# Earlier row turning on SyncE, and one add moved on VectorE, in the expert stage of a two-block transformer kernel

## The chip, the cores and the metric

One core of a Trainium2 chip runs the whole program in one launch. The metric is device time in microseconds. The kernel before took 2484.03 us as the median of three runs (2469.17 to 2486.34).

## The reference

Two transformer blocks over 512 tokens of width 1024: the first with mLSTM and latent attention and a squared-ReLU feed-forward, the second with retention, differential attention and a PEER layer. The change touches only that last layer, a mixture of 16384 single-neuron experts:

```python
def block(xb):                                   # xn: (512, 1024), u and v: (16384, 1024)
    q = (xb @ wq).reshape(t, PEER_HEADS, 2, PEER_DQ // 2)
    s = jnp.einsum('thpd,hpkd->thpk', q, subkeys)
    s_top, i_top = lax.top_k(s, K)
    ...
    e = i1 * N_KEYS + i2                         # 8 heads x 16 picks for each token
    g = jax.nn.softmax(c_top, axis=-1)
    ue = jnp.take(u, e, axis=0)
    ve = jnp.take(v, e, axis=0)
    act = jax.nn.gelu(jnp.einsum('thkd,td->thk', ue, xb), approximate=False)
    return jnp.einsum('thk,thkd->td', (g * act), ve)
```

## The kernel before

**The layer as dense products.** The kernel gathers nothing. It multiplies the tokens by every row of u (an up product), takes the Gelu, multiplies by a gate matrix that is zero for experts not picked, and multiplies by v (a down product) into the output. Each float32 operand is split into a bfloat16 high half and a bfloat16 low half, and each product runs in three passes (high by high, high by low, low by high).

**Groups and steps.** The 16384 experts are 32 groups of 512. The up products and Gelus of groups 0 to 10 (`EARLY` = 11) are done ahead of the stage and stored in HBM as `early_activations`. The stage then has 11 iterations, i = 0 to 10. Each handles one live group, g = 11 + i, and one stored group, i. TensorE (PE) runs, in iteration i: `expert_up(11+i)`, 96 matmuls on the turned rows of u; `whole_down(i)`, 96 matmuls in 8 outputs of 12; and, for i < 10, `seven_down(2i+1)`, 84 matmuls in 14 outputs of 6, the down product of the live group as seven products of half-size blocks. Groups 22 to 31 follow, all live: `expert_up`, then `seven_down` of the group before. I call these nine seven-product steps (steps 22 to 30, each beside `live_hidden` of its own group) the late part. A down product writes its outputs to four banks of PSUM in turn, so output n waits until add n−4 of VectorE has read its bank (`down_bank_free`, semaphore `ex_add`). Line 1735 is the matmul of every down product, line 1991 that of every up product.

**VectorE (DVE).** `live_hidden` handles a live group: for each half (p = 0, 1) the gate multiplies (line 2698), `part_lows` (lines 2741, 2742), `part_adds` (lines 2749 to 2755, five operations that form sums and differences of blocks) and `part_sums_lows` (line 2759), which raises `part_lo_done`. Between the pieces of half 1 stand the adds of the down product that PE runs meanwhile, `add(0)`, `add(1)`, and so on: for i < 11 these are `add_whole` (line 2704), later `add_part` (lines 2712 to 2716). `stored_hidden(i+1)` handles a stored group: for each of four tiles a gate multiply on `gelu_back` (it waits for `gelu_in`, the load of the stored activations), two adds of `seven_down(2i+1)`, a low half (line 2729), two more adds.

**ScalarE (ACT) and GpSimd (POOL)** split the rows of u and v. ACT makes the high halves (`first_blocks`, `half_highs`, `u_high`) in program order, and in iteration i+1 `first_blocks` stands behind the four `stored_tile`s (line 1403), which wait for the gate multiplies of `stored_hidden`. POOL makes the low halves and the sums of blocks: `first_blocks` (lines 925 to 935), `half_lows` (line 911), `u_low` (line 919, the rows of u for the next group, raises `u_split_lo`), `last_blocks`.

**SyncE (SP)** issues the DMAs in program order, in iteration i: gates for step 2i+2 (line 654), v for step 2i+2 (line 640), u for group g+3 (line 640, waits for `u_split_lo`), gates for step 2i+3, the stored activations `load_gelu(i+1)` (line 659, waits for `part_lo_done`, since the buffer holds pieces of `live_hidden` until then), the turning of the rows of group g+1, v for step 2i+3. Turning is `turn_rows(half)`, two DMA transposes from `u_split` to `arena` (line 668) that raise `u_across`. `expert_up(g+1)` waits for it. The transposes of group g+1 overwrite the rows that `expert_up(g)` reads, so they wait for `ex_a`, which PE raises at the end of each of the four tiles of an up product. Only iteration 0 has another order: there the turning stands right behind the load of u.

Of the kernel before, what the change touches and what calls it, by code (L numbers as in the profile page):

```python
# [109 lines left out]
def build(nc, ins, out):  # L110

    ctx = ExitStack()
    with ctx:
# [3 lines left out]
        def sem(name):  # L117
            return ctx.enter_context(nc.semaphore(name))
# [182 lines left out]
        SELECTED, GATED, EARLY, PRE = 25, 16, 11, 12  # L301
# [72 lines left out]
        ex_a, ex_gelu, ex_mul, ex_b, ex_add = (sem(n) for n in ("ex_a", "ex_gelu", "ex_mul", "ex_b", "ex_add"))  # L374
# [37 lines left out]
        def z_width(c):  # L412
            return CW if c < 3 else TAIL
# [95 lines left out]
        def _(sp):  # L509
# [9 lines left out]
            for p, c in enumerate(Z_ORDER):  # L519
                n = z_width(c)  # L520
# [93 lines left out]
            for m in range(1, 15):  # L614
                i, r = divmod(m - 1, 4)
                load, g = ((load_ff2, 2 * i), (load_ff1, 2 * i + 2), (load_ff2, 2 * i + 1), (load_ff1, 2 * i + 3))[r]
                if m == 14:
                    load, g = load_ff2, 7
# [47 lines left out]
            def turn_rows(half):  # L666
                for h in range(2):
                    sp.dma_start_transpose(turned_u[:, h, 2 * half:2 * half + 2, :, :].rearrange("p j k e -> p (j k) e"),  # L668
                                           u_split[:, h, half * 2 * D:(half + 1) * 2 * D]).then_inc(u_across[half], 16)
# [4 lines left out]
            for p in range(SOON, 2 * PRE):  # L674
                pre_pair(p, p < 2 * PRE - 1)
                if p in LATE_LOADS:
                    g = LATE_LOADS.index(p)
# [7 lines left out]
            for n in range(16):  # L685
                store_gates(n)
                if n in (3, 7):
                    g = 10 + n // 4
# [15 lines left out]
            for i in range(EARLY):  # L704
                g = EARLY + i
                sp.wait_ge(ex_mul, 4 * (2 * i) + 4)
                load_gates(2 * i + 2)
                sp.wait_ge(w_lo, S_EX + 2 * i + 2)
                load_v(2 * i + 2)
                if i == 0:  # L710
                    sp.wait_ge(ex_a, 4 * g + 4)
                    load_u(13)
                sp.wait_ge(u_split_lo, i + 1)
                load_u(g + 3)
                if i == 0:
                    for half in range(2):
                        turn_rows(half)
                sp.wait_ge(ex_mul, 4 * (2 * i + 1) + 4)
                load_gates(2 * i + 3)
                if i < EARLY - 1:  # L720
                    sp.wait_ge(part_lo_done, 2 * i + 2)
                    load_gelu(i + 1)
                if i >= 1:
                    sp.wait_ge(ex_a, 4 * g + 4)
                    for half in range(2):
                        turn_rows(half)
                if i < EARLY - 1:
                    sp.wait_ge(v_lo, 7 * i + 7)
                    load_v(2 * i + 3)
            for g in range(2 * EARLY, EX_GROUPS):  # L730
# [1365 lines left out]
        def _(dve):  # L2096
# [138 lines left out]
            for t in range(NT):  # L2235
# [32 lines left out]
                half = A_ROPE // 2  # L2268
# [259 lines left out]
            for i in range(H * NT + 3):  # L2528
# [15 lines left out]
                if i >= 3:  # L2544
                    n = i - 3
# [3 lines left out]
                if 2 <= i <= H * NT + 1:  # L2549
                    n = i - 2  # L2550
# [5 lines left out]
                if 1 <= i <= H * NT:  # L2556

                    n = i - 1
# [203 lines left out]
            def live_hidden(g, s, l, buf, par, copy, gate_loads, add, count):  # L2762

                dve.wait_ge(gates_in[par], gate_loads)
                part_gelu(s, g, par, 0)
                part_gelu(s, g, par, 1)
                part_lows(l, buf, 0)
                part_adds(l, 0, copy)
                part_sums_lows(l, buf, 0)
                part_gelu(s, g, par, 2)  # L2770
                part_gelu(s, g, par, 3)
                add(0)
                part_lows(l, buf, 1)
                add(1)
                add(2)
                part_adds(l, 1, copy)
                add(3)
                add(4)
                part_sums_lows(l, buf, 1)
                for n in range(5, count):  # L2780
                    add(n)

            dve.sem_inc(ex_add, 4)
# [78 lines left out]
```

## Time and profile before

| | us |
|---|---|
| median of three runs | 2484.03 |
| lowest, highest | 2469.17, 2486.34 |
| the profiled execution | 2469.17 |
| its span, first to last instruction | 2467.3 |
| PE busy with matmuls in the span | 2338.8 (95%) |
| DVE, POOL, ACT busy | 1358.8, 1181.8, 915.0 |

The mean granted clock of TensorE is 0.979 of full speed. The stage with the change runs from about 1330 us to 2440 us of the span. A row of a timeline is: start, duration (of the merged run when it holds several), engine, line, operation, out<-in, count, and in brackets the idle time before it and what ended that. For SPq the duration is the time for which SP's queue was held by issuing; the transfer itself lands later.

### The profile page before, as it was taken

The numbers are of one execution on the slowest core, as the hardware profiler recorded it, in microseconds if no ns is written. First come the engines' busy times: TensorE is split into PE (matmuls) and PEld (weight loads), VectorE is DVE, ScalarE is ACT, GpSimd is POOL, SyncE is SP. The second block draws the span as 40 slices with busy tenths as digits, with TensorE's granted clock in tenths as the row PEclk, the third lists the DMA queues.
The fourth block names the chain that finished last, engine by engine and source line by source line (L and its number), as shares of the span: only waits on it lengthen the run. The fifth ranks groups of instructions, "written<-read, shape, count | busy, mean of one in ns | idle before, by whom it ended". The sixth has DMA issues, their size and how long they took to land.

```text
span 2467.3 us, 30009 instructions
## 1 busy us (share of the span) xinstructions
PE 2338.8 (95%) x11557; PEld 1161.4 (47%) x11557; DVE 1358.8 (55%) x2755; ACT 915.0 (37%) x1091; POOL 1181.8 (48%) x544
## 2 busy tenths in 40 slices
PE   7999999999999989998999699999999989999998
PEld 3456554444444545543665244444444434444443
DVE  2658464545416526899994454454544434545455
ACT  3233333333414433111785333333333333434332
POOL 0000446666442456310001566666666666787773
PEclk9999999999999999999999899999999999999999
DMA  6020258989842159644578756666666666666541
GB/s 210 22 82 1 103 175 244 262 241 257 235 137 69 35 169 237 183 152 147 224 300 330 222 153 190 189 188 184 192 188 182 188 173 179 180 181 176 156 116 43
DMA packets 401656, 425.05 MB, mean 172 GB/s; under 512 B 275578, under 2 KB 342270, under 8 KB 388740
## 3 DMA queue, kind: packets, MB, share of 16 engines
q1 hardware_dynamic: 395204, 411.93, 55.6%
q10 hardware_dynamic: 6336, 11.54, 1.3%
q8 instruction: 77, 1.26, 0.2%
q14 instruction: 39, 0.32, 0.0%
HBM read 283.97 MB, written 72.35 MB: 144 GB/s over the span
## 4 chain that ended last, share of the span: by engine, by line
PE 42%; DVE 17%; POOL 14%; ACT 8%; issue 7%; SPq 6%; DMA 6%; POOLq 0%; ACTq 0%; DVEq 0%
PE ps L1735 23%; SPq L668 5%; POOL split L925 4%; PE ps L1991 3%; POOL u_split L919 2%; DMA ring<-in_peer_v 2%; PE ps L2030 2%; POOL ring L935 2%; POOL ring L932 2%; PE ps L1513 2%; DMA gate_matrix<-split 1%; ACT split L1339 1%; PE ps L1822 1%; ACT u_split L1329 1%; PE ps L1820 1%
## 5 line engine op out<-in xcount | busy, mean ns | idle before, releaser
L1735 PE MATMUL ps<-split,arena 128*128 128x512 bf16 x3984 | 880.9, 382 | 49.2 <-DVE consts L2716 24.0
L1735 PEld LDWEIGHTS ps<-split,arena 128*128 128x128 bf16 x3984 | 389.7, 98 | 534.9 <-issue 50.6
L925 POOL TENSOR_TENSOR split<-ring,split 128x1024 bf16<-128x1024 f32 x140 | 297.1, 2134 | 315.3 <-ACT split L1342 315.3
L1991 PE MATMUL ps<-arena 128*128 128x512 bf16 x1920 | 420.1, 380 | 7.4 <-DMA arena<-u_split 7.4
L813 POOL TENSOR_TENSOR split<-ring,split 128x4096 bf16<-128x4096 f32 x26 | 207.2, 7970 | 215.0 <-ACT split L1141 212.6
L1991 PEld LDWEIGHTS ps<-arena 128*128 128x128 bf16 x1920 | 188.4, 98 | 235.9 <-DMA arena<-u_split 7.9
L1735 PE MATMUL ps<-arena,split 128*128 128x512 bf16 x1344 | 296.3, 380 | 1.5 <-DVE arena L2452 1.4
L1342 ACT ACTIVATE split<-ring 128x1024 bf16<-128x1024 f32 x140 | 144.2, 1052 | 239.7 <-POOL ring L935 69.9
L2698 DVE TENSOR_TENSOR ps<-ps,arena 128x512 f32<-128x512 f32 x84 | 56.6, 695 | 319.7 <-ACT ps L1385 319.7
L911 POOL TENSOR_TENSOR split<-ring,split 128x1024 bf16<-128x1024 f32 x44 | 92.3, 2131 | 251.7 <-ACT split L1339 251.7
L1735 PEld LDWEIGHTS ps<-arena,split 128*128 128x128 bf16 x1344 | 143.1, 107 | 147.6 <-DVE arena L2452 5.5
L919 POOL TENSOR_TENSOR u_split<-ring,u_split 128x1024 bf16<-128x1024 f32 x80 | 167.8, 2131 | 21.9 <-ACT u_split L1329 21.9
L1991 PE MATMUL ps<-arena,ring 128*128 128x512 bf16 x768 | 167.2, 381 | 0.0
L1141 ACT ACTIVATE split<-ring 128x4096 bf16<-128x4096 f32 x29 | 104.7, 3609 | 153.6 <-PE ps L1735 153.6
L1307 ACT ACTIVATE split<-ps 128x1024 f32<-128x1024 f32 x64 | 123.7, 2015 | 18.1 <-DMA gate_matrix<-split 7.2
L1991 PEld LDWEIGHTS ps<-arena,ring 128*128 128x128 bf16 x768 | 75.5, 98 | 90.9 <-issue 1.3
L818 POOL TENSOR_TENSOR u_split<-arena,u_split 128x1024 bf16<-128x1024 f32 x48 | 109.1, 2288 | 1.1
L2464 DVE TENSOR_TENSOR x_sb<-ps,x_sb 128x512 f32<-128x512 f32 x64 | 44.2, 691 | 107.0 <-PE ps L1735 107.0
L1403 ACT ACTIVATE arena<-arena 128x512 bf16<-128x512 f32 x44 | 27.7, 630 | 181.0 <-DVE arena L2698 181.0
L2030 PE MATMUL ps<-arena,ring 128*128 128x512 bf16 x384 | 93.2, 378 | 0.0
L1398 ACT ACTIVATE arena<-ps 128x1024 bf16<-128x1024 f32 x40 | 41.0, 1024 | 138.9 <-DVE ps L2755 138.9
L1513 PE MATMUL ps<-ring,arena 128*128 128x512 f32 (+1 forms) x192 | 81.5, 580 | 0.8 <-ACT arena L998 0.8
(345 smaller groups left out, 3136.6 us busy)
## 6 DMA issues: line engine op xcount, KB each, us to landing
ring<-in_peer_v SPq DMA_DIRECT2D x32, 2048.0 KB, 8.3
ring<-in_peer_u SPq DMA_DIRECT2D x20, 2048.0 KB, 8.2
ring<-in_w_ff SPq DMA_DIRECT2D x16, 2048.0 KB, 8.2
gate_matrix<-split SPq DMA_DIRECT2D x16, 2048.0 KB, 8.4
arena<-gate_matrix SPq DMA_DIRECT2D x32, 1024.0 KB, 6.7
arena<-in_peer_u SPq DMA_DIRECT2D x48, 512.0 KB, 4.8
turned_table<-u_split SPq DMA_DIRECT2D x48, 512.0 KB, 5.6
ring<-turned_table SPq DMA_DIRECT2D x12, 2048.0 KB, 9.0
```

Source lines behind the costliest of these rows:

```text
L668: sp.dma_start_transpose(turned_u[:, h, 2 * half:2 * half + 2, :, :].rearrange("p j k e -> p (j k) e"), u_split[:, h, half * 2 * D:(half + ...
L813: pool.tensor_tensor(split[:, s4 % 2, 1, :], ring[:, (s4 + 5) % RING, :], split[:, s4 % 2, 0, :], ALU.subtract).then_inc(w_lo, 1)
L818: pool.tensor_tensor(pre_split[:, b, 1, :], pre_rows[:, b, :], pre_split[:, b, 0, :], ALU.subtract).then_inc(pre_lo, 1)
L919: low_done = pool.tensor_tensor(u_split[:, 1, cols], ring[:, slot, cols], u_split[:, 0, cols], ALU.subtract)
L925: pool.tensor_tensor(part_place(i, 1), block, part_place(i, 0), ALU.subtract).then_inc(v_lo, 1)
L1141: act.activation(split[:, s4 % 2, 0, :], ring[:, j4, :], ACT.Copy).then_inc(w_hi, 1)
L1307: act.activation(gate_block[n // 4 % 2][:, :, at:at + HB].rearrange("p n t -> p t n"), gate_banks(n), ACT.Copy).then_inc(gate_out, 1)
L1342: act.activation(part_place(i, 0), block, ACT.Copy).then_inc(v_hi, 1)
L1513: mm = pe.matmul(bank(2 + n % 2)[:, 0:z_width(c)], hT[:, k, r * P:(r + 1) * P], w[:, k, :], start=k == 0, stop=k == KD - 1)
L1735: mm = pe.matmul(dst, a(k), b(k), start=n == 0, stop=n == len(terms) - 1)
L1991: mm = pe.matmul(up_bank(j), a, b, start=n == 0, stop=n == len(terms) - 1)
L2030: mm = pe.matmul(up_bank(m), *terms[n], start=n == 0, stop=n == len(terms) - 1)
```

## The change

There are two edits.

On SP, in iterations 1 to 10, the turning moves up. It stood behind the gates for step 2i+3 and `load_gelu(i+1)`, and now stands right behind `load_u(g+3)`, ahead of both. Its one wait for all four tiles becomes a wait for two tiles ahead of the first half and for four ahead of the second. `load_v(2i+3)` now directly follows `load_gelu(i+1)`.

On DVE, in every `live_hidden`, `part_adds` of half 1 moves up by one add (ahead of `add(2)`), and `part_sums_lows` of half 1 too (ahead of `add(4)`).

```diff
                 sp.wait_ge(u_split_lo, i + 1)
                 load_u(g + 3)
-                if i == 0:
-                    for half in range(2):
-                        turn_rows(half)
+                for half in range(2):
+                    if i >= 1:
+                        sp.wait_ge(ex_a, 4 * g + (2 * half + 2))
+                    turn_rows(half)
                 sp.wait_ge(ex_mul, 4 * (2 * i + 1) + 4)
                 load_gates(2 * i + 3)
                 if i < EARLY - 1:
                     sp.wait_ge(part_lo_done, 2 * i + 2)
                     load_gelu(i + 1)
-                if i >= 1:
-                    sp.wait_ge(ex_a, 4 * g + 4)
-                    for half in range(2):
-                        turn_rows(half)
-                if i < EARLY - 1:
                     sp.wait_ge(v_lo, 7 * i + 7)
                     load_v(2 * i + 3)
```

```diff
                 add(0)
                 part_lows(l, buf, 1)
                 add(1)
+                part_adds(l, 1, copy)
                 add(2)
-                part_adds(l, 1, copy)
                 add(3)
-                add(4)
                 part_sums_lows(l, buf, 1)
-                for n in range(5, count):
+                for n in range(4, count):
                     add(n)
```

On SP, one of the iterations 1 to 9 reads so before, from the load of v for step 2i+2 on (`ring` holds rows of u and v, `arena<-gate_matrix` is a load of gates, `arena<-early_activations` is `load_gelu`):

```order
L640 DMA ring<-in_peer_v 128x4096 [waits w_lo]
L640 DMA ring<-in_peer_u 128x4096 [waits u_split_lo]
L654 DMA arena<-gate_matrix 128x16x128 [waits ex_mul]
L659 DMA arena<-early_activations 128x2048 [waits gelu_stored1,gelu_stored2,gelu_stored0,part_lo_done]
L668 DMA_TRANSPOSE arena<-u_split 128x16x128 [waits ex_a]
L668 DMA_TRANSPOSE arena<-u_split 128x16x128 x3
L640 DMA ring<-in_peer_v 128x4096 [waits v_lo]
```

The same place after the change:

```order
L640 DMA ring<-in_peer_v 128x4096 [waits w_lo]
L640 DMA ring<-in_peer_u 128x4096 [waits u_split_lo]
L668 DMA_TRANSPOSE arena<-u_split 128x16x128 [waits ex_a]
L668 DMA_TRANSPOSE arena<-u_split 128x16x128
L668 DMA_TRANSPOSE arena<-u_split 128x16x128 [waits ex_a]
L668 DMA_TRANSPOSE arena<-u_split 128x16x128
L654 DMA arena<-gate_matrix 128x16x128 [waits ex_mul]
L659 DMA arena<-early_activations 128x2048 [waits gelu_stored1,gelu_stored2,gelu_stored0,part_lo_done]
L640 DMA ring<-in_peer_v 128x4096 [waits v_lo]
```

Four transposes are now ahead of the gates and of the stored activations.

On DVE, `live_hidden` of group 22, the first of the late part, from `add(0)` on, before (`consts<-ps` and `x_sb<-ps` are adds, 2741 and 2742 are `part_lows`, 2749 to 2755 `part_adds`, 2759 `part_sums_lows`):

```order
L2716 TENSOR_TENSOR consts<-ps,consts 128x512 [waits ex_b]
L2741 TENSOR_TENSOR arena<-ps,arena 128x2x256 [waits part_hi_done]
L2742 TENSOR_TENSOR arena<-ps,arena 128x256
L2716 TENSOR_TENSOR consts<-ps,consts 128x512 [waits ex_b] x2
L2749 TENSOR_TENSOR ps<-ps,arena 128x256 [waits part_step]
L2750 TENSOR_TENSOR ps<-ps,arena 128x256
L2752 TENSOR_TENSOR arena<-ps,arena 128x256 [waits part_step]
L2753 TENSOR_TENSOR ps<-ps,arena 128x256
L2755 TENSOR_TENSOR ps<-ps,arena 128x256 [waits part_step]
L2716 TENSOR_TENSOR consts<-ps,consts 128x512 [waits ex_b]
L2716 TENSOR_TENSOR x_sb<-ps,x_sb 128x512 [waits ex_b]
L2759 TENSOR_TENSOR arena<-ps,arena 128x4x256 [waits part_hi_done]
```

And after (the file is four lines shorter ahead of this place, so line 2716 is now 2712, 2749 is 2745, and so on):

```order
L2712 TENSOR_TENSOR consts<-ps,consts 128x512 [waits ex_b]
L2737 TENSOR_TENSOR arena<-ps,arena 128x2x256 [waits part_hi_done]
L2738 TENSOR_TENSOR arena<-ps,arena 128x256
L2712 TENSOR_TENSOR consts<-ps,consts 128x512 [waits ex_b]
L2745 TENSOR_TENSOR ps<-ps,arena 128x256 [waits part_step]
L2746 TENSOR_TENSOR ps<-ps,arena 128x256
L2748 TENSOR_TENSOR arena<-ps,arena 128x256 [waits part_step]
L2749 TENSOR_TENSOR ps<-ps,arena 128x256
L2751 TENSOR_TENSOR ps<-ps,arena 128x256 [waits part_step]
L2712 TENSOR_TENSOR consts<-ps,consts 128x512 [waits ex_b] x2
L2755 TENSOR_TENSOR arena<-ps,arena 128x4x256 [waits part_hi_done]
```

`add(2)` is now behind the five operations of `part_adds`, and `add(4)` behind `part_sums_lows`. Nothing is added or removed on any engine.

## Rows read from the trace of the kernel before

**Rows 1.** Page, busy time of PE: us, share, count.
```profile
PE 2338.8 (95%) x11557; PEld 1161.4 (47%) x11557; DVE 1358.8 (55%) x2755; ACT 915.0 (37%) x1091; POOL 1181.8 (48%) x544
```
**Rows 2.** Waits of PE, 1447 to 2012 us: total, times, longest.
```profile
PE ps L1735 <- DVE consts L2716: 11.2, 7, 2.8
```
**Rows 3.** Timeline of PE, iterations 0, 5 and 10.
```profile
1411.89 15.33 PE L1735 MATMUL ps<-split,arena 128*128 128x512 bf16 x60 [8.64 <-DVE consts L2712]
...
1691.73 26.06 PE L1735 MATMUL ps<-split,arena 128*128 128x512 bf16 x120
1720.08 14.80 PE L1735 MATMUL ps<-split,arena 128*128 128x512 bf16 x60 [2.28 <-DVE consts L2716]
1734.71 20.88 PE L1991 MATMUL ps<-arena 128*128 128x512 bf16 x96
...
2001.07 20.88 PE L1735 MATMUL ps<-split,arena 128*128 128x512 bf16 x96
2029.31 23.30 PE L1991 MATMUL ps<-arena 128*128 128x512 bf16 x96 [7.36 <-DMA arena<-u_split]
```
**Rows 4.** Timeline of SP's queue, iterations 1, 5 and 10.
```profile
1457.82 0.33 SPq L640 DMA_DIRECT2D ring<-in_peer_u  x1
...
1702.86 0.33 SPq L640 DMA_DIRECT2D ring<-in_peer_u  x1
...
1707.94 3.62 SPq L659 DMA_DIRECT2D arena<-early_activations  x1
1711.60 14.15 SPq L668 DMA_TRANSPOSE arena<-u_split  x4
...
2012.33 0.33 SPq L640 DMA_DIRECT2D ring<-in_peer_u  x1
...
2013.27 19.04 SPq L668 DMA_TRANSPOSE arena<-u_split  x4
```
**Rows 5.** Timeline of SP's queue, iteration 0.
```profile
1384.56 0.33 SPq L640 DMA_DIRECT2D ring<-in_peer_u  x1
1384.93 15.97 SPq L668 DMA_TRANSPOSE arena<-u_split  x4
...
1401.73 2.02 SPq L659 DMA_DIRECT2D arena<-early_activations  x1
```
**Rows 6.** Timeline of DVE, first gate multiply of the stored group, iterations 0 and 5.
```profile
1410.45 0.69 DVE L2698 TENSOR_TENSOR arena<-arena 128x512 f32<-128x512 f32 x1 [11.65 <-DMA arena<-early_activations]
...
1718.64 0.69 DVE L2698 TENSOR_TENSOR arena<-arena 128x512 f32<-128x512 f32 x1 [5.29 <-DMA arena<-early_activations]
```
**Rows 7.** Timeline of POOL, behind the stored tiles of step 2.
```profile
1427.64 2.13 POOL L925 TENSOR_TENSOR split<-ring,split 128x1024 bf16<-128x1024 f32 x1 [26.04 <-ACT split L1342]
...
1449.41 8.38 POOL L919 TENSOR_TENSOR u_split<-ring,u_split 128x1024 bf16<-128x1024 f32 x4
```
**Rows 8.** Timeline of DVE and PE, one of the nine steps of the late part.
```profile
2262.40 0.68 DVE L2716 TENSOR_TENSOR consts<-ps,consts 128x512 f32<-128x512 f32 x1
...
2264.86 1.28 DVE L2716 TENSOR_TENSOR consts<-ps,consts 128x512 f32<-128x512 f32 x2
...
2265.60 2.76 PE L1735 MATMUL ps<-split,arena 128*128 128x512 bf16 x12 [0.99 <-DVE consts L2716]
2266.05 0.42 DVE L2749 TENSOR_TENSOR ps<-ps,arena 128x256 f32<-128x256 f32 x1
...
2267.64 0.43 DVE L2755 TENSOR_TENSOR ps<-ps,arena 128x256 f32<-128x256 f32 x1
...
2267.98 0.68 DVE L2716 TENSOR_TENSOR consts<-ps,consts 128x512 f32<-128x512 f32 x1
...
2268.72 9.24 PE L1735 MATMUL ps<-split,arena 128*128 128x512 bf16 x42 [0.36 <-DVE consts L2716]
```
**Rows 9.** Timeline of SP's queue, two transposes with no load ahead of them.
```profile
2329.24 4.55 SPq L668 DMA_TRANSPOSE arena<-u_split  x2
```

## The prediction

> **What bounds the kernel now.** I read the page first, for the share of each engine. PE is busy for 95% of the span [rows 1], so there is little idle time to win back and a change can cost more than it can gain. Next I read the waits of PE over iterations 1 to 9 of the stage. In 555 us there are 11.2 us of waits for DVE [rows 2]. The timeline of PE shows their place: 120 matmuls run through, then PE stops, then, at 1720.08, 60 more run [rows 3]. The 120 are the 96 of `whole_down` and four outputs of `seven_down`, and the fifth output needs a bank that `add_part(0)` of the live group has to read. On DVE that add stands behind the first gate multiply of the stored group, and this multiply waits for the stored activations, 5.29 us at 1718.64 [rows 6]. So the load of the stored activations arrives just about in time, and PE feels each further microsecond of delay. In iteration 10 PE waits 7.36 us for the turned rows of group 22, and the 96 matmuls behind the wait take 23.30 us where they take 20.88 us elsewhere [rows 3]. That wait is what an earlier turning can remove.
>
> The timeline of SP's queue is the view that decides. I count from T, the issue of the load of u, since SP waits there for POOL (`u_split_lo`). In iteration 5, T is 1702.86 [rows 4]. `expert_up` had ended by then: `whole_down` began at 1691.73 [rows 3]. So both new waits on `ex_a` are met at T and cost nothing, and all four transposes are issued right behind the load of u. How long they hold the queue is the question. Issuing is not free here: four transposes held SP for 14.15 us in iteration 5 and 19.04 us in iteration 10 [rows 4].
>
> **Iteration 0 already runs in the new order.** It has load of u, four transposes, gates, stored activations, v. There T is 1384.56, the transposes hold the queue for 15.97 us, and the stored activations are issued at 1401.73, T + 17.2 [rows 5]. In iteration 5 they are issued at T + 5.1 and the transposes come after [rows 4]. The data reach DVE at 1410.45, T + 25.9, in iteration 0 and at 1718.64, T + 15.8, in iteration 5 [rows 6]. PE's stall at the fifth output is 8.64 us in iteration 0, against 2.28 in iteration 5 and 0 to 2.8 in the others [rows 2, 3].
>
> **Why it does not catch up.** The stall feeds the next T. The tiles of the stored group are gated one by one between PE's outputs. ACT splits v only behind the fourth tile, and POOL waits for ACT: its idle time of 26.04 us ends at 1427.64. From there the blocks of v, half of the stored v and the rows of u take 30.2 us, to 1457.8 [rows 7], and the next load of u goes out at 1457.82 [rows 4]. So the cycle is T, stored activations at DVE (+25.9), next T (+47.4), 73.3 us in all. From 1457.82 to 2012.33 there are nine cycles of the old order [rows 4], 554.5 us, 61.6 us each.
>
> **The first term.** The cycle grows from 61.6 to 73.3 us, by 11.65 us, for the nine cycles that begin in iterations 1 to 9: + 104.9 us. A lower bound is the shift of the data against iteration 5 alone, 10.1 us nine times, 91 us. An upper bound takes the longest hold of the queue, 19.04 us [rows 4], in place of 15.97 [rows 5], 3.1 us more per cycle: 133 us. I take 105, since iteration 0 is the same order of the same instructions. The slower clock after each stall is in it, since iteration 0 shows it too: 60 matmuls in 15.33 us after 8.64 us without one, against 14.80 after 2.28 [rows 3]. PE itself has time in the cycle: its 276 matmuls take 60 us at 26.06 us for 120 [rows 3], so with some slow clock it will show a stall of about 11 us per iteration.
>
> Moved past by the turning are the gates for step 2i+3, needed only by the next live group, and the stored activations, counted above. `load_v(2i+3)` is issued at T + 19.2 instead of T + 22.9, but ACT takes it up only behind the fourth stored tile, so I price that at nothing. If it hid a wait of ACT, iteration 0 has the same order and the term includes it.
>
> **The second term, iteration 10.** There no stored activations follow. In the old order `expert_up(22)` starts at 2029.31, T + 17.0 [rows 3, 4]. Without the gates ahead, the transposes hold the queue for about 16.0 instead of 19.04 us [rows 4, 5], and the first is issued 0.6 us sooner, so the rows are there at about T + 13.4. PE gets there at T + 10.7: the next T comes 30.8 us after the end of the stalled `seven_down` (1411.89 + 15.33 = 1427.2 to 1457.82 [rows 3, 4]), and two runs of 20.7 us lie after that end. The wait falls from 7.4 to about 2.7 us. With some of the 2.4 us of slow clock I take − 4 us. The bounds are 0 and − 9.8.
>
> **The third term, the add on DVE.** In the late part PE waits 0.99 us for `add(1)` (outputs 5 and 6 follow) and 0.36 us for `add(3)`, then starts output 7 at 2268.72 [rows 8]. Before, `add(1)` and `add(2)` run as a pair from 2264.86, `part_adds` from 2266.05 to 2268.07, `add(3)` from 2267.98. After, `add(1)` is the same, `part_adds` starts at about 2265.45 and ends at 2267.5, and `add(2)` and `add(3)` follow, to 2268.1 and 2268.7. PE starts output 5 at 2265.60 as before, ends it at 2266.9, and now waits for `add(2)` until 2268.1. Output 6 takes 1.3 us, so output 7 starts at 2269.4, 0.7 us later. `part_sums_lows` is done 0.6 us earlier, for which nobody on PE waits. Nine steps: + 6 us, bounds 0 and + 12 (both waits doubled). In iterations 0 to 10 the outputs of `whole_down` are 2.6 us apart (26.06 us for ten [rows 3]), PE does not wait at that place, and I price the edit at nothing. `part_lo_done` comes sooner there, but SP is still held by the transposes then: T + 5.1 against T + 16.3.
>
> **The sum.** 105 − 4 + 6 = + 107 us. Against the profiled execution, 2469.17 us, that is 2576. This execution was the fastest of the three, and the median is 14.9 us above it, which would give 2591. I predict between the two, 2584 us.
>
> **A rule weighed against the trace.** The trace shows queue time and transfer of about the same size: in iteration 0 the four transposes held SP for 15.97 us [rows 5]. The Trainium skill, page "DMA: Bandwidth & Descriptors", section "Issuing engines are not separate DMA queues", says that the time on the sequencer to initiate a DMA "is usually small relative to the DMA itself". By that rule the moved transposes would hardly delay the loads behind them, the first term would be nothing, and the time would be that of rival C below. The trace disagrees with it for these transposes.
>
> **The rivals.**
>
> B, the queue is held for less. Two transposes with no load ahead of them took 4.55 us [rows 9], four would take 9.1 instead of 15.97. The cycle would be 66.4 us, nine cycles + 43, the sum + 45: 2514 us, or 2529 on the median. For it: much of the hold may be the load ahead of the transposes, and this may drain otherwise in another iteration. Against it: a load of u of 2 MB stands directly ahead of the transposes, as in iteration 0.
>
> C, the other side: the earlier turning is hidden. The price is decided on SP between T and the stored activations. Before, SP had 5.1 us there, so if the four transposes held it for under about 4.5 us, the stored activations would go out as before. Then the transposes would not compete with them, the 11.2 us of stalls [rows 2] would go with about 5 us of slow clock (14.80 us for 60 matmuls against 13.0 at the full rate, three times [rows 3]), and up to 9.8 us of iteration 10 too, against + 6 of the add: − 20, 2449 us, or 2464 on the median. Against it: the shortest hold of four in the rows is 14.15 us [rows 4].
>
> D, the stall is absorbed. If DVE or ACT had slack of 10 us in the cycle, only the third term and the second would be left, + 2: within 1%. Against it: iteration 0 gave nothing back by the next T.
>
> **How the numbers follow.** The forecast has 0.82, B 0.10, C 0.05, D 0.03. The bounds of the forecast alone are 91 − 9.8 + 0 on the profiled execution, 2550, and 133 + 0 + 12 on the median, 2629. The upper corner needs all three bounds at once and I cut it at 2618. Towards B I reach down to 2540, which leaves out B, C, D and a little of the forecast, 2 in 10. 1% of the time is 25 us, about what a measurement can tell from no change. Forecast and B are slower by more: 0.92. C counts as faster by over 1% for most of its span, 0.04, and D with the rest of C as within 1%, 0.04.
>
> **What would show each step right or wrong.** On SP's queue, iterations 1 to 9: transposes held for about 16 us, stored activations issued at T + 17, T's 73 us apart. On DVE: a wait of about 11 us for the stored activations in each. On PE: a stall of 8 to 11 us at the fifth output of `seven_down`, nine times. In iteration 10: 2 to 4 us for the turned rows. In the late part: steps longer by 0.7 us, with the second wait at output 6 in place of output 7. The prediction is wrong if the transposes hold SP for much under 12 us behind the load of u, or if the T's stay near 62 us apart in spite of the later data.

## The result, and the profile after

| | before | after |
|---|---|---|
| median, us | 2481.38 (4 runs, the three of above and a fourth, 2469.17 to 2486.34) | 2563.96 (4 runs, 2561.97 to 2575.89) |
| ratio, 95% interval | | 1.0351 (1.0301 to 1.0400) |
| profiled execution: span | 2467.3 | 2573.6 |

The kernel became slower by 3.5%. All times below that are read from timelines come from the profiled executions. The two spans differ by 106.3 us, more than the medians: the runs of each kernel fall into two groups some 10 us apart (before 2469 us and 2479 to 2486, after 2562 to 2565 and 2575 to 2576), the profile of before is from the faster group and that of after from the slower, and between groups of the same kind the kernels are 93 to 94 us apart.

The page after, busy time of each engine, answers to [rows 1]:

```profile
PE 2360.8 (92%) x11557; PEld 1171.5 (46%) x11557; DVE 1372.8 (53%) x2755; ACT 915.0 (36%) x1091; POOL 1183.8 (46%) x544
```

The work is the same, and PE's share falls from 95% to 92%. The waits of PE after, over nine iterations, from 1457 to 2126 us (total, times, longest), answer to [rows 2]:

```profile
PE ps L1731 <- DVE consts L2712: 101.7, 9, 12.3
```

They were 11.2 us. The timeline of PE after, iterations 1, 5 and 10, answers to [rows 3]:

```profile
1457.95 26.06 PE L1731 MATMUL ps<-split,arena 128*128 128x512 bf16 x120
1495.84 15.91 PE L1731 MATMUL ps<-split,arena 128*128 128x512 bf16 x60 [11.82 <-DVE consts L2712]
...
1789.56 15.83 PE L1731 MATMUL ps<-split,arena 128*128 128x512 bf16 x60 [11.31 <-DVE consts L2712]
...
2116.30 20.88 PE L1731 MATMUL ps<-split,arena 128*128 128x512 bf16 x96
2140.07 22.45 PE L1987 MATMUL ps<-arena 128*128 128x512 bf16 x96 [2.88 <-DMA arena<-u_split]
```

The stall stands where it stood, between the fourth and the fifth output of `seven_down`, and is 10.5 to 12.3 us long each time. The timeline of SP's queue after answers to [rows 4]:

```profile
1394.15 0.33 SPq L640 DMA_DIRECT2D ring<-in_peer_u  x1
...
1467.99 0.33 SPq L640 DMA_DIRECT2D ring<-in_peer_u  x1
...
1762.23 0.33 SPq L640 DMA_DIRECT2D ring<-in_peer_u  x1
1762.60 15.42 SPq L668 DMA_TRANSPOSE arena<-u_split  x4
1778.06 0.92 SPq L654 DMA_DIRECT2D arena<-gate_matrix  x1
1779.14 1.18 SPq L659 DMA_DIRECT2D arena<-early_activations  x1
...
2126.36 0.33 SPq L640 DMA_DIRECT2D ring<-in_peer_u  x1
```

T of iteration 5 is 1762.23. The stored activations are issued at T + 16.9, where it was T + 5.1. On DVE after, this is where they are taken up, answering to [rows 6]:

```profile
1788.12 0.69 DVE L2694 TENSOR_TENSOR arena<-arena 128x512 f32<-128x512 f32 x1 [14.33 <-DMA arena<-early_activations]
```

That is T + 25.9. From the T of iteration 1 to that of iteration 10 it is now 2126.36 − 1467.99 = 658.4 us, nine times 73.2. It was 554.5 us.

**Where the 106.3 us are.** I add up the stretches between events that both timelines have.

| stretch | before | after | difference |
|---|---|---|---|
| start to T of iteration 0 | 1384.56 | 1394.15 | + 9.6 |
| T 0 to T 1 | 73.3 | 73.8 | + 0.6 |
| T 1 to T 10 | 554.5 | 658.4 | + 103.9 |
| T 10 to `expert_up(22)` | 17.0 | 13.7 | − 3.3 |
| from there to the end | 438.0 | 433.5 | − 4.5 |

The first line lies ahead of everything that the change touches. In the first 400 us the windows of the two profiles read so (PE busy and count, then the other engines, last PE's granted clock, DMA share and GB/s), before and after:

```profile
0.00:400.00 400.00, 368.93 (x1609) 204.84 (x1610) 216.82 (x502) 132.26 (x211) 88.77 (x62) 0.98 0.34 108
```

```profile
0.00:400.00 400.00, 369.85 (x1566) 207.10 (x1567) 212.94 (x499) 127.62 (x209) 84.14 (x61) 0.95 0.31 103
```

The same instructions got a clock of 0.95 instead of 0.98, and PE came through 43 matmuls fewer in that time. This is not the change's doing: `e8_adds_first` below, with SP's order of before, has 0.95 in the same window too. Without that line the change costs 96.7 us in the profiles, 3.9%, inside the interval of the ratio.

The last line of the table is the surprise. The late part became faster. One of its steps after, PE and then DVE, answering to [rows 8]:

```profile
2326.16 8.09 PE L1731 MATMUL ps<-split,arena 128*128 128x512 bf16 x36
2335.30 10.53 PE L1731 MATMUL ps<-split,arena 128*128 128x512 bf16 x48 [1.06 <-DVE consts L2712]
```

```profile
2332.04 0.68 DVE L2712 TENSOR_TENSOR consts<-ps,consts 128x512 f32<-128x512 f32 x1
2332.64 0.42 DVE L2745 TENSOR_TENSOR ps<-ps,arena 128x256 f32<-128x256 f32 x1
...
2334.57 1.28 DVE L2712 TENSOR_TENSOR consts<-ps,consts 128x512 f32<-128x512 f32 x2
```

PE waits once, 1.06 us ahead of output 6, and not at all for `add(1)`, where it had waited 0.99 us. The steps are 40.23 us long (2295.07 to 2335.30, start to start of such a row) instead of 40.84. The first of the nine steps is different. There PE still waits for `add(1)`, and then for `add(2)` too:

```profile
2212.08 1.47 PE L1731 MATMUL ps<-split,arena 128*128 128x512 bf16 x6 [0.99 <-DVE consts L2712]
2214.61 10.53 PE L1731 MATMUL ps<-split,arena 128*128 128x512 bf16 x48 [1.06 <-DVE consts L2712]
```

From its first matmul to the next up product this down product takes 23.77 us (2201.20 to 2224.97), against 23.12 before (2091.30 to 2114.42).

### The profile page after: what moved, and what is told of

Its sections match the earlier page's. It is cut to its first block, busy times and chain, and to the rows that moved or that the text cites. A ratio compares the mean times of both kernels' runs of the same rounds, so it can differ in the third digit from the quotient of the medians.

```text
span 2573.6 us, 30009 instructions
## 1 busy us (share of the span) xinstructions
PE 2360.8 (92%) x11557; PEld 1171.5 (46%) x11557; DVE 1372.8 (53%) x2755; ACT 915.0 (36%) x1091; POOL 1183.8 (46%) x544
## 4 chain that ended last, share of the span: by engine, by line
PE 45%; POOL 20%; DVE 11%; issue 7%; SPq 7%; DMA 6%; ACT 3%; POOLq 0%; DVEq 0%; ACTq 0%
PE ps L1731 26%; SPq L668 6%; POOL u_split L915 5%; POOL split L921 5%; DMA arena<-early_activations 3%; POOL split L907 3%; PE ps L1987 3%; PE ps L2026 2%; POOL ring L928 2%; POOL ring L931 2%; PE ps L1509 2%; DMA gate_matrix<-split 1%; PE ps L1818 1%; PE ps L1816 1%; PE ps L1507 1%
## 5 line engine op out<-in xcount | busy, mean ns | idle before, releaser
L1731 PE MATMUL ps<-split,arena 128*128 128x512 bf16 x3984 | 894.4, 386 | 139.0 <-DVE consts L2712 114.3
L2694 DVE TENSOR_TENSOR arena<-arena 128x512 f32<-128x512 f32 x44 | 30.1, 683 | 173.6 <-DMA arena<-early_activations 141.0
```

The costliest lines, as they stand in the source:

```text
L1731: mm = pe.matmul(dst, a(k), b(k), start=n == 0, stop=n == len(terms) - 1)
```

## The experiments

The theory at this point: the four transposes delay the stored activations by 11 us, and since POOL's next work waits for the last stored tile, the delay is paid again in each cycle. The late part is bound by something other than PE's wait for an add. The rivals stand in the expectations.

### One edit at a time

`e1_sp_only` has the edit on SP and the adds as before, here against the changed kernel:

```diff
                 add(0)
                 part_lows(l, buf, 1)
                 add(1)
-                part_adds(l, 1, copy)
                 add(2)
+                part_adds(l, 1, copy)
                 add(3)
+                add(4)
                 part_sums_lows(l, buf, 1)
-                for n in range(4, count):
+                for n in range(5, count):
```

> Only the edit on SP, the order on VectorE as before. Theory (queue hold feeds the next T): T's 73.2 us apart in iterations 1 to 9 as with both edits (658 us from the first to the tenth), against 554.5 before, wait for the turned rows in iteration 10 near 2.9 us, late part in steps of 40.84 us as before; sum + 100 us against before, ratio 1.040. Rival (part of the loss comes from the adds that moved on VectorE): T's closer than 70 us, ratio under 1.03.

Measured: 1.0378 (1.0339 to 1.0417). The T's of iterations 1 and 10 are 1472.43 and 2127.18, 654.8 us, 72.8 each. PE waits 2.76 us for the turned rows. The steps of the late part are 40.84 us, with the two waits of before:

```profile
2294.48 2.76 PE L1731 MATMUL ps<-split,arena 128*128 128x512 bf16 x12 [0.99 <-DVE consts L2712]
2297.60 9.24 PE L1731 MATMUL ps<-split,arena 128*128 128x512 bf16 x42 [0.36 <-DVE consts L2712]
...
2335.32 2.76 PE L1731 MATMUL ps<-split,arena 128*128 128x512 bf16 x12 [0.99 <-DVE consts L2712]
```

So the whole loss belongs to the edit on SP.

`e2_dve_only` is the opposite, the kernel before with the adds of the change.

```diff
-                add(2)
                 part_adds(l, 1, copy)
+                add(2)
                 add(3)
-                add(4)
                 part_sums_lows(l, buf, 1)
-                for n in range(5, count):
+                for n in range(4, count):
```

> Only the edit on VectorE, the order on SP as before. Theory (the late part is bound by a ring of ACT, POOL and VectorE, in which part_adds of half 1 stands): steps of the late part 40.23 us instead of 40.84, in all - 5 us, ratio 0.998. Rival (the gain of the late part in the changed kernel comes from the order on SP or from chance): steps stay 40.84 us. By the prediction's third term they would be 41.5 us. In iterations 1 to 9 both theories expect T's 61.6 us apart or up to 0.6 less, since the stored activations wait for part_lo_done there, which comes 0.6 us sooner.

Measured: 0.9994 (0.9972 to 1.0017), T's 61.5 us apart (1459.16 to 2012.32), steps of 40.24 us with the one wait of 1.06. The span is 2463.1 us against 2467.3. The theory holds in the timeline. The timed runs can't tell so small a gain from none.

### Is it SP's queue, or the transfers?

`e3_gelu_on_act` is the changed kernel with the stored activations issued by ACT, so that SP's hold can't delay them.

```diff
                 sp.wait_ge(ex_mul, 4 * (2 * i + 1) + 4)
                 load_gates(2 * i + 3)
                 if i < EARLY - 1:
-                    sp.wait_ge(part_lo_done, 2 * i + 2)
-                    load_gelu(i + 1)
                     sp.wait_ge(v_lo, 7 * i + 7)
...
                 part_sums_high(i, 1, 1)
+                if i < EARLY - 1:
+                    act.wait_ge(part_lo_done, 2 * i + 2)
+                    for j in range(3):
+                        act.wait_ge(gelu_stored[j], 16 * ((4 * (i + 2) - j + 2) // 3))
+                    act.dma_start(gelu_back, gelu_dram[:, i + 1, :, :]).then_inc(gelu_in, 16)
```

> The changed kernel, but the load of the stored activations is issued from ACT's queue, behind part_lo_done, so that it does not stand behind the four transposes. Theory (SP's queue held by issuing is the cause): data at VectorE by T + 16 to 19, T's 61 to 65 us apart, total within 1% of before or a few us under it. Rival (the transposes take the DMA engines, whichever queue the load stands in): data at T + 24 or later, T's 71 us apart or more, total as the changed kernel, 1.035.

Measured: 1.0229 (1.0197 to 1.0260), T's 70.0 us apart (1456.33 to 2086.12). Neither expectation was met. This is iteration 1 of that kernel, SP's queue, ACT's queue and DVE:

```profile
1456.33 0.33 SPq L640 DMA_DIRECT2D ring<-in_peer_u  x1
1456.70 26.57 SPq L668 DMA_TRANSPOSE arena<-u_split  x4
```

```profile
1460.81 0.33 ACTq L1431 DMA_DIRECT2D arena<-early_activations  x1
```

```profile
1478.69 0.69 DVE L2697 TENSOR_TENSOR arena<-arena 128x512 f32<-128x512 f32 x1 [10.82 <-DMA arena<-early_activations]
```

The load went out at T + 4.5, with an issue of 0.33 us, and reached DVE at T + 22.4. Over the nine iterations it reached DVE at T + 19.2 to 25.9. The median from issue to landing was 17.2 us, twice the 8.7 us in the changed kernel. In the kernel before, where the load goes out at about the same time behind the load of u but ahead of the transposes, it was 9.7 us. The transposes, in turn, held SP for 26.57 us. So the two slow each other though they stand in different queues, as they would if they share the DMA engines. Freeing the load from SP's queue wins only 3 of the 11 us per cycle.

`e9_turn_before_u` asks the same from the other side. In iterations 1 to 10 the transposes stand ahead of the load of u as well.

```diff
                 sp.wait_ge(u_split_lo, i + 1)
-                load_u(g + 3)
+                if i == 0:
+                    load_u(g + 3)
                 for half in range(2):
                     if i >= 1:
                         sp.wait_ge(ex_a, 4 * g + (2 * half + 2))
                     turn_rows(half)
+                if i >= 1:
+                    load_u(g + 3)
```

> The changed kernel, but in iterations 1 to 10 the four transposes stand ahead of the load of u too, then u, gates, stored activations. Theory A (the time that all transfers ahead take on the DMA engines counts): stored activations at VectorE again at T + 25 to 27, T's 73 us apart, ratio 1.035 as the changed kernel. Theory B (only the hold of SP's queue counts, and transposes without a load ahead are held 9 to 10 us): stored activations issued at T + 11 and at VectorE by T + 20, T's 67 us apart, ratio under 1.020.

Measured: 1.0338 (1.0296 to 1.0380). Iteration 1, SP's queue and DVE:

```profile
1468.59 9.63 SPq L668 DMA_TRANSPOSE arena<-u_split  x4
1478.26 0.82 SPq L640 DMA_DIRECT2D ring<-in_peer_u  x1
1479.13 0.55 SPq L654 DMA_DIRECT2D arena<-gate_matrix  x1
1479.85 6.27 SPq L659 DMA_DIRECT2D arena<-early_activations  x1
```

```profile
1492.48 0.69 DVE L2697 TENSOR_TENSOR arena<-arena 128x512 f32<-128x512 f32 x1 [12.34 <-DMA arena<-early_activations]
```

T is here the issue of the first transpose. The hold is 9.63 us instead of 15.01 in the same iteration of the changed kernel, as theory B has it, and the stored activations go out at T + 11.3. They still reach DVE only at T + 23.9 (23.7 to 24.9 over the nine, where the changed kernel has 25.1 to 26.9), and the loads of u are 71.9 us apart (1478.26 to 2124.95 over nine). The load is issued over 5 us sooner, but only some 1.5 us of that arrive: from issue to landing it takes a median of 13.1 us, where it took 8.7. Theory A is right in substance, though the data came a microsecond or so sooner than it said, and the cycle is 1.3 us shorter. The hold in SP's row is only the visible side of it: what counts is the work of all the transfers that are ahead of the load.

`e4_half_ahead` changes the dose. Only two transposes are ahead of the stored activations, two behind.

```diff
-                for half in range(2):
-                    if i >= 1:
-                        sp.wait_ge(ex_a, 4 * g + (2 * half + 2))
-                    turn_rows(half)
+                if i >= 1:
+                    sp.wait_ge(ex_a, 4 * g + 2)
+                turn_rows(0)
+                if i == 0 or i == EARLY - 1:
+                    if i >= 1:
+                        sp.wait_ge(ex_a, 4 * g + 4)
+                    turn_rows(1)
...
                     load_gelu(i + 1)
+                    if i >= 1:
+                        sp.wait_ge(ex_a, 4 * g + 4)
+                        turn_rows(1)
```

> The changed kernel, but in iterations 1 to 9 only the first half (two transposes) stands ahead of the gates and the stored activations, the second half directly behind them. Theory (each us of hold ahead of the stored activations is a us of the cycle): hold of about 10.5 us, stored activations issued at T + 11.6, T's 67.5 us apart (nine: 608 us), ratio 1.019. Rival (the load suffers from any transposes near it, before or behind): T's 71 us apart or more. Rival (there is slack of some us in the cycle): T's under 65 us.

Measured: 1.0209 (1.0173 to 1.0245), T's 68.3 us apart (1469.61 to 2084.55, 614.9 us), against 61.6 with none ahead and 73.2 with four. The first two transposes held SP for 10.13 us in iteration 1, and the load was issued at T + 11.5. There is no slack to fill: two transposes cost 6.7 us per cycle, four 11.6.

### Does the delay go round through ACT's order?

`e5_mixed` is the changed kernel with ACT's splits of v between the stored tiles in iterations 1 to 10.

```diff
-                for j in range(4):
-                    stored_tile(i, j)
-                first_blocks(i, *v_place(s), s - 2 if i >= 1 else None)
...
+                    stored_tile(i, 0)
+                    stored_tile(i, 1)
+                    act.wait_ge(ring_in[slot], arrived(slot, rounds))
+                    product_summed(act, s - 2, 0)
+                    block_high(0, b11)
+                    product_summed(act, s - 2, 2)
+                    block_high(2, b21)
+                    stored_tile(i, 2)
+                    act.wait_ge(v_sums, 4 * i + 1)
+                    block_high(1, b11)
+                    stored_tile(i, 3)
+                    product_summed(act, s - 2, 3)
+                    act.wait_ge(v_sums, 4 * i + 2)
+                    block_high(3, b12)
```

> The changed kernel (both edits), with ACT's order altered in iterations 1 to 10: the splits of the first two blocks of v stand behind the second stored tile, the third split behind the third tile and the fourth behind the fourth, where all four stood behind the fourth tile. Theory (the late data feed the next T through ACT's order, since POOL can only start behind the fourth stored tile): T's 61 to 64 us apart though the stored activations still come at T + 26, ratio under 1.00. Rival (the outputs of PE, and not the place of the splits, time POOL; late data cost what they cost): T's over 70 us apart, ratio near 1.03.

Measured: 1.0041 (1.0020 to 1.0062), T's 64.0 us apart (1449.96 to 2026.22). SP is in the order of the change and the data are as late as in the changed kernel. In iteration 1 they reach DVE at T + 26.9:

```profile
1476.88 0.69 DVE L2712 TENSOR_TENSOR arena<-arena 128x512 f32<-128x512 f32 x1 [5.65 <-DMA arena<-early_activations]
```

The next T is 1515.99, 39.1 us behind that. The changed kernel needed 48.0 us for the same way (1494.40 to 1542.36). The difference is where POOL starts on v. In the changed kernel the fourth stored tile on ACT is at 1510.52, and POOL waits for ACT's split behind it. So it starts 17.8 us behind the data. With ACT's new order it starts 7.5 us behind them (changed kernel, then `e5_mixed`):

```profile
1512.18 2.13 POOL L921 TENSOR_TENSOR split<-ring,split 128x1024 bf16<-128x1024 f32 x1 [29.98 <-ACT split L1338]
```

```profile
1484.42 2.56 POOL L921 TENSOR_TENSOR split<-ring,split 128x1024 bf16<-128x1024 f32 x1 [10.56 <-ACT split L1338]
```

PE's stalls over the nine iterations fall from 101.7 us to 25.7 us, in eight. So nearly all of the loss is gone with the cause of the delay still there. It was ACT's order that made the delay recur. The expected ratio under 1.00 was too good: some stalls of 2 to 5 us and the slow clock behind them are left.

### A better order

`e10_last_only` keeps of the change what should pay, in the kernel before: the adds, and the earlier turning in iteration 10 alone.

```diff
-                if i == 0:
+                if i in (0, EARLY - 1):
                     for half in range(2):
+                        if i >= 1:
+                            sp.wait_ge(ex_a, 4 * g + (2 * half + 2))
                         turn_rows(half)
...
-                if i >= 1:
+                if 1 <= i < EARLY - 1:
                     sp.wait_ge(ex_a, 4 * g + 4)
```

> The kernel before with two parts of the change that should pay: the turning ahead of the gates in iteration 10 alone, and the order of adds on VectorE. Theory: T's 61.5 us apart, wait for turned rows in iteration 10 2.9 us instead of 7.4, late part 40.23 us: - 9 us, ratio 0.996. Rival (these gains are absorbed elsewhere): ratio 1.000.

Measured: 0.9989 (0.9967 to 1.0011). The span is 2460.2 us, 7 less than before. The wait for the turned rows is 4.20 us in place of 7.36, more than the 2.9 expected (PE is there at T + 9.9 and the rows at T + 14.1), and the late part has steps of 40.24 us:

```profile
2026.64 3.59 PE L1993 MATMUL ps<-arena 128*128 128x512 bf16 x8 [4.20 <-DMA arena<-u_split]
```

Again the timed runs don't tell this from no change.

`e6_v_first` moves the turning the other way, behind the load of v, here against `e10_last_only`:

```diff
                     load_gelu(i + 1)
-                if 1 <= i < EARLY - 1:
-                    sp.wait_ge(ex_a, 4 * g + 4)
-                    for half in range(2):
-                        turn_rows(half)
                 if i < EARLY - 1:
                     sp.wait_ge(v_lo, 7 * i + 7)
                     load_v(2 * i + 3)
+                if 1 <= i < EARLY - 1:
+                    sp.wait_ge(ex_a, 4 * g + 4)
+                    for half in range(2):
+                        turn_rows(half)
```

> SP in the order load of u, gates, stored activations, v for step 2i+3, turning last; in iteration 10 the turning ahead of the gates; the order of adds on VectorE as changed; ACT as before. Theory (stored activations with nothing beside them): data at VectorE at T + 13 to 15, T's 60 to 61.6 us apart since POOL still waits for the fourth stored tile, wait for turned rows in iteration 10 near 3 us, late part 40.23 us: - 10 to - 15 us, ratio 0.995. Rival (the turned rows come too late for the next up product, as they are issued 14 us later): PE waits for arena<-u_split in iterations 1 to 9, ratio over 1.00.

Measured: 0.9900 (0.9866 to 0.9934), better than expected. T's are 59.9 us apart (1469.57 to 2008.51), and PE's stalls in iterations 2 to 9 come to 2.0 us. PE never waits for turned rows there. The data reach DVE at T + 13.8 to 15.6, as in the kernel before. What went is the rest: ACT no longer waits for v (before, 10.3 us in six waits in iterations 2 to 9), and PE has no stall over 1 us. The order on SP alone does this, since `e10_last_only` differs only in it and its interval, 0.9967 to 1.0011, lies apart.

`e7_v_first_mixed` joins two edits shown above, SP's order of `e6_v_first` and ACT's order of `e5_mixed`.

> The kernel of the label e6_v_first with ACT's order of the label e5_mixed. Theory: POOL starts about 8 us earlier, the cycle falls under PE's own 60 us, PE has no stall at the fifth output in iterations 2 to 9 and T's are 59.9 us apart: - 25 us against before, ratio 0.990. Rival (v or ACT's tiles become late in their place): stalls of 1 us or more remain in most iterations, ratio 0.995 or more.

Measured: 0.9883 (0.9856 to 0.9911). In the waits of PE from 1489 to 2028 us there is no row at all, and its timeline runs through:

```profile
1548.78 20.88 PE L2011 MATMUL ps<-arena 128*128 128x512 bf16 x96
1569.50 39.01 PE L1755 MATMUL ps<-split,arena 128*128 128x512 bf16 x180
1608.35 20.88 PE L2011 MATMUL ps<-arena 128*128 128x512 bf16 x96
```

An iteration is 59.6 us, all matmuls. The interval of the ratio overlaps that of `e6_v_first`, so the timed runs don't show that ACT's order adds something there. This bears on `e5_mixed` too: where the data come in time ACT's order is no large gain, so what it saves in `e5_mixed` is the loss that late data cause.

### What bounds the late part?

`e8_adds_first` goes one add further than the change, on the kernel before.

```diff
                 add(0)
                 part_lows(l, buf, 1)
-                add(1)
-                add(2)
                 part_adds(l, 1, copy)
-                add(3)
-                add(4)
+                add(1)
+                add(2)
                 part_sums_lows(l, buf, 1)
-                for n in range(5, count):
+                for n in range(3, count):
```

> The kernel before, with part_adds of half 1 ahead of add(1) and part_sums_lows ahead of add(3), one add earlier than in the change. Theory (a ring through ACT and POOL bounds the late part and part_sums_high stands in it): steps of 39.6 us, or as long as PE's own wait allows. Rival (PE's wait for add(1) takes over, since add(1) comes 2 us later against PE): one wait of 1.5 to 2 us per step and steps of 40.6 to 41 us.

Measured: 1.0009 (0.9989 to 1.0030). Steps of 40.97 us with one wait of 1.95, as the rival had it:

```profile
2148.01 6.64 PE L1735 MATMUL ps<-split,arena 128*128 128x512 bf16 x30
2156.59 11.83 PE L1735 MATMUL ps<-split,arena 128*128 128x512 bf16 x54 [1.95 <-DVE consts L2716]
```

So PE's wait and what stands ahead of `add(1)` on DVE both count. The ring, a chain of work that passes through several engines and comes back to its start one step later, shows on ACT and POOL. Behind `part_adds` of half 1 ACT does `part_sums_high` (line 1398, after the change 1394) and then the splits that POOL waits for. One step of the kernel before, then one of the changed kernel:

```profile
2268.11 1.02 ACT L1398 ACTIVATE arena<-ps 128x1024 bf16<-128x1024 f32 x1 [3.28 <-DVE ps L2755]
2270.15 2.14 POOL L925 TENSOR_TENSOR split<-ring,split 128x1024 bf16<-128x1024 f32 x1 [0.68 <-ACT split L1342]
```

```profile
2334.69 1.02 ACT L1394 ACTIVATE arena<-ps 128x1024 bf16<-128x1024 f32 x1 [2.68 <-DVE ps L2751]
2336.74 2.13 POOL L921 TENSOR_TENSOR split<-ring,split 128x1024 bf16<-128x1024 f32 x1
```

ACT's wait is 0.6 us shorter, and POOL's wait of 0.68 us is gone. In the kernel before, ACT does the second Gelu 13.2 us after the up product began (2236.94), behind a split that waited for a sum of POOL:

```profile
2249.16 1.06 ACT L1342 ACTIVATE split<-ring 128x1024 bf16<-128x1024 f32 x1 [5.30 <-POOL ring L945]
2250.12 0.58 ACT L1385 ACTIVATE ps<-ps 128x512 f32<-128x512 f32 x1
```

In `e2_dve_only` the same Gelu comes 11.9 us after the beginning (2235.20 to 2247.06), 1.3 us sooner, because POOL's sums come sooner. `add(1)` on DVE is sooner by as much, 26.6 us behind the beginning instead of 27.9.

`e11_late_act` takes the Gelu out from behind POOL's sums, on the kernel of `e7_v_first_mixed`.

```diff
                 live_gelu(g, 0)
                 if block_six:
-                    fifth_sixth(l - 1, 1 - slot, g - 2)
+                    b11, b12, b21, b22 = (v_block(1 - slot, e, c) for e in range(2) for c in range(2))
+                    product_summed(act, g - 2, 5)
+                    block_high(4, b22)
                 live_gelu(g, 1)
                 if block_six:
-                    seventh(l - 1, 1 - slot, g - 2)
+                    act.wait_ge(v_sums, 4 * (l - 1) + 3)
+                    block_high(5, b11)
                 down_summed(act, g - 2)
                 part_high(g, l, buf, 0, 0)
+                if block_six:
+                    seventh(l - 1, 1 - slot, g - 2)
```

> The kernel of the label e7_v_first_mixed, and in the loop of the late part ACT does the second Gelu ahead of the split that waits for POOL's third sum, and part_high of half 0 ahead of the split that waits for POOL's fourth. Theory (the late part is bound by a ring in which VectorE's adds come late because ACT's Gelu and part_high wait behind POOL's sums): adds 0 to 3 come 2 us or more earlier against PE, the wait of 1.06 us goes, steps of 39.0 to 39.3 us instead of 40.23, in all - 8 to - 10 us against e7, ratio 0.985. Rival (POOL itself bounds the step; its work is near 35 us of 40): steps stay at 40.0 us or more.

Measured: 0.9845 (0.9815 to 0.9876), against the kernel before. From the second step on the steps are 38.85 us long, and PE doesn't stop in them:

```profile
2221.46 18.29 PE L1760 MATMUL ps<-split,arena 128*128 128x512 bf16 x84
2239.59 20.88 PE L2016 MATMUL ps<-arena 128*128 128x512 bf16 x96
```

That is a little shorter than the 39.0 expected, 180 matmuls with nothing between them. POOL was not the bound by itself. The median, 2434.39 us, is the lowest of all the kernels. The interval overlaps that of `e7_v_first_mixed` (0.9856 to 0.9911), so this step is shown by the timeline and not by the timed runs.

## Why the prediction came out, point by point

- **Iteration 0 as the model of the new order.** Shown. The four transposes held SP for 15.4 us in iteration 5 (predicted 16), the stored activations went out at T + 16.9 (17.2) and reached DVE at T + 25.9 (25.9). Two sizes beside it were low. DVE's wait for the stored activations was 14.3 us on average and not about 11, and PE's stalls were 10.5 to 12.3 us and not 8 to 11.
- **The first term.** + 103.9 us measured, + 104.9 predicted, cycles of 73.2 us against 73.3. That the delay recurs because of ACT's order was the step that I was least able to read off a row. `e5_mixed` shows it.
- **What holds the data back.** I put the price on SP's queue, and priced rivals B and C by the length of the hold. That was the wrong quantity. In `e9_turn_before_u` the hold was the 9 to 10 us of rival B, and the cycle was 71.9 us and not 66.4. In `e3_gelu_on_act` no hold was left in front of the load, and the cycle was 70.0. Iteration 0 had given the right sum because its transfers, not only its issues, stood in the new order. The paragraph on a rule weighed against the trace leans on the hold too. [rows 5] show that alone and no transfer, so they can't show the two to be of about the same size. In the kernel before a transpose of this stage held SP for a median of 2.7 us and landed 4.8 us after its issue. The first term was not nothing, but the runs put that down to the transfers more than to the time on SP: over 5 us less hold (`e9_turn_before_u`) took only 1.3 us off the cycle.
- **The second term, iteration 10.** − 3.3 us measured, − 4 predicted. The wait is 2.88 us where I had 2.7. (The way from the end of `seven_down` to the next T, 30.8 us in the prediction, is 30.6 by its own rows, which puts PE at T + 10.8, where it was.)
- **The third term, the add on DVE.** Wrong in its sign. I had + 6 us; the late part gained 4.5 us, of which 0.9 is the faster clock of `expert_up(22)` (22.45 for 23.30 us). The step that failed is "PE starts output 5 at 2265.60 as before". I held the start of DVE's chain fixed against PE and moved only the pieces behind it. In the first step that was so, and it took 0.65 us more, where I had 0.7. But the earlier `part_adds` of half 1 lets ACT's `part_sums_high` and POOL's next splits and sums start 0.6 us sooner, and through ACT's Gelu this comes back to DVE one step later. `add(1)` then ends before PE asks for it, and the wait of 0.99 us goes. My bounds, 0 and + 12, shut the gain out without a reason.
- **The sum.** 2564 us measured, 2584 predicted, inside the range. The profiles give + 96.7 us for the change against + 107, and the third term is that difference. The medians are 82.6 us apart (75 to 99 by the interval of the ratio), and like runs 93 to 94, as said with the result. So the change cost somewhat less than the + 107 that I added up, by the timed runs as by the profiles.

## What to carry to other kernels

When a transfer is moved ahead of another, look for what waits for the one that is pushed back, and ask whether that wait returns in the next iteration: 11 us of delay became 104 us because an in-order engine put its next work behind the late data. If one iteration of a loop already runs in the new order, its cycle from event to the same event is the best estimate there is, better than a sum over instructions. And before an engine's wait is taken as the bound of a periodic stretch, follow who starts that engine's chain in the next period, since a change that looks harmful at the wait can shorten the ring.

## What the runs showed of the hardware

- Plain loads and DMA transposes slow each other also when different engines issue them, as they would if they share the DMA engines. The load of 1 MB took 8.7 us from issue to landing when it was issued behind them on the same queue (changed kernel), 9.7 us when it was issued ahead of them (before), and 17.2 us beside them from another queue (`e3_gelu_on_act`), where the four transposes held SP for 23.6 to 30.3 us instead of 15.0 to 16.7. That they share the engines is the reading of this, no row shows it directly.
- The hold of four transposes is 9.63 us with no load ahead of them (`e9_turn_before_u`) and 15.4 us behind a load of 2 MB (changed kernel). A good third of the hold in that row is the load's.
- Each stall of 10.5 to 12.3 us was followed by 60 matmuls in 14.4 to 15.9 us, where they take 13.11 us after waits of 0.27 to 1.44 us (kernel before). The granted clock in these nine stretches is 0.82 to 0.91, and 1.00 in the 120 matmuls ahead of the stall. So the slow clock costs 1.3 to 2.8 us per stall. After waits of 2.3 to 2.8 us it cost 1.5 to 1.7 us in the kernel before (clock 0.88 to 0.90), but nothing after two waits of 2.45 and 2.64 us in `e5_mixed` (1.00).
